# Expert weights of a mixture-of-experts layer loaded in transfers of 1 MB in place of 2 MB

## The chip, the cores and the metric

The kernel runs on one core of a Trainium2 chip. The metric is the device time of one execution in microseconds; the median of three runs before the change is 1462.79 us (1462.68 to 1463.17). Engines are called as in the profile: PE is TensorE's matmuls, PEld its weight loads, DVE is VectorE, ACT ScalarE, POOL GpSimd, SP SyncE, whose queue issues every data transfer of this kernel; SPq and PEq are the instruction sequencers of SP and PE.

## What is computed

Two transformer blocks run on 256 tokens of 1024 features, all in float32. The first block mixes a short convolution, a gated delta rule and a stick-breaking attention, and ends with a dense feed-forward layer. The second has two kinds of attention and then a mixture of experts: 32 experts, of which each token takes 4. The change lies in the experts' part:

```python
def expert_block(args):
    xb, e = args
    hh = xb @ w1[e] + b1[e]                  # w1[e]: 1024 x 2048, 8 MB
    return swiglu_clamped(hh) @ w2[e] + b2[e]   # w2[e]: 1024 x 1024, 4 MB
```

The outputs of a token's 4 experts are summed with the router's gates. All 32 experts are used, so 32 times 12 MB of weights, 403 MB, have to come from device memory.

## The kernel before

The program is written by hand for each engine: what stands in one engine's function is its order, and semaphores tie the engines together.

**The experts' weights.** An expert has six pieces of 2 MB, each 128 partitions by 4096 numbers: pieces 0 to 3 are w1 (`r < 4`), pieces 4 and 5 are w2. `EXPERT_PIECES` (lines 51 to 54) lists all 192 of them in the order of loading; an expert's two w2 pieces come after the next expert's four w1 pieces. Piece number `n` of that list goes into buffer `n % 11` (`slot_of`, line 240; `NSLOT` is 11). Eight of the buffers lie in the tensor `low`, three in `high_part`, and the profile's rows name them so.

**SP, the loads.** `expert_piece` (line 383) issues the transfer of one piece, at line 387: 128 rows of 16 KB, with a semaphore of the buffer (`slot<s>_loaded`) that rises by 16 when all has landed. One piece is issued at line 379. The next ten (lines 391 to 410) are issued while the attention before the experts still runs, each as its buffer becomes free. The other 181 come from the loop at line 428: for each, `released` (line 420) makes SP wait until PE has done with the piece that lay in that buffer 11 places earlier in the list, and then the transfer is issued. SP does these waits and transfers strictly in order.

**PE, the use.** Tokens are handled in passes of 32 per expert; an expert has one pass or more, a number known at run time only. `up_pass` (line 1300) multiplies by w1 in `up1` (line 1269): for each of the four pieces it waits for the buffer (`loaded(kk)`, line 1350), then does 8 matmuls of 512 columns, 4 for each half `b` of the piece, and signals `wused` after pieces 0 to 2 and `w1` after piece 3. After the first half of piece 0 come 4 matmuls for the bias (line 1280). `down_pass` (line 1315) does the same with w2 in `down1` (line 1286): 16 matmuls of 256 columns for each of two pieces, with the signals `w2_half` and `w2`. The order is: up of expert j, then down of expert j - 1 (lines 1375 to 1379). In the profile, each of these float32 matmuls stands as two, so a w1 piece has 16 rows of line 1275 and a w2 piece 32 of line 1292.

The last two pieces of the list are the w2 pieces of expert 31. After its `down1` come the last `scatter`, the normalisation on ACT and DVE, and the two transfers of the output (line 439).

```python
            of_last, of_expert = None, None
            for n in range(NSLOT, 6 * NE):
                j, r = EXPERT_PIECES[n - NSLOT]
                ...
                released(last, r)
                expert_piece(e, n)
```

Of the kernel before, what the change touches and what calls it, by code (L numbers as in the profile page):

```python
# [28 lines left out]
NPIECE = 4096  # L29
PIN, PADA, PMO, PUP, PDN, PIN2, POUT = 7, 12, 2, 11, 6, 6, 2  # L30
NSLOT1, NLOW, NSLOT = 4, 8, 11
# [15 lines left out]
assert len(PIECE_OF) + len(SIDE) == len(PIECES)  # L47
NPMAX = 64
NE = 32

EXPERT_PIECES = [(0, r) for r in range(6)] + [(1, r) for r in range(5)]
for _j in range(2, NE):
# [23 lines left out]
def first_block_and_moe(nc, consts, vecs, stream, bada, rows, natb, w1, w2, b1, b2, x, out):  # L76
    ctx = ExitStack()
    with ctx:
# [9 lines left out]
        def S(name):  # L88
            if name not in sems:
                sems[name] = ctx.enter_context(nc.semaphore(name))  # L90
            return sems[name]
# [148 lines left out]
        def slot_of(n):  # L240

            s = n % NSLOT
            return ring[:, s, :] if s < NLOW else at((base + 4096, CST + NLASTING, SM + 248)[s - NLOW], NPIECE)
# [35 lines left out]
        slot_base = [len(names.split()) for names in IN_SLOT] + [0] * (NSLOT - NSLOT1 - 1) + [len(SIDE)]  # L279
# [43 lines left out]
        def _(sp):  # L323
# [52 lines left out]
            for piece_ in (("in2", 4), ("in2", 3), ("out", 0)):  # L376
                load(N_OF[piece_])
            sp.wait_ge(S("ada"), SIDE[-1] + 1)
            sp.dma_start(slot_of(NSLOT - 1), w2[2:3].rearrange("a p n -> (a p) n")).then_inc(S(f"slot{NSLOT - 1}_loaded"), 16)
            for piece_ in (("in2", 5), ("out", 1)):  # L380
                load(N_OF[piece_])

            def expert_piece(e, n):

                r = EXPERT_PIECES[n][1]
                src = w1[bass.ds(4 * e + r, 1)] if r < 4 else w2[bass.ds(2 * e + r - 4, 1)]
                sp.dma_start(slot_of(n), src.rearrange("a p n -> (a p) n"))\
                  .then_inc(S(f"slot{n % NSLOT}_loaded"), 16)

            sp.wait_ge(*used(N_OF["in2", 5]))  # L390
            expert_piece(0, 2)
# [25 lines left out]

                return sp.value_load(passes[0:1, 72 + NE + j:73 + NE + j], min_val=0, max_val=NPMAX - 1)

            def released(last, r):  # L420

                if r < 3:
                    sp.wait_ge(S("wused"), 3 * last + r + 1)
                else:
                    sp.wait_ge(S(("w1", "w2_half", "w2")[r - 3]), last + 1)

            of_last, of_expert = None, None
            for n in range(NSLOT, 6 * NE):
                j, r = EXPERT_PIECES[n - NSLOT]
                if of_last != j:  # L430
                    last, of_last = last_pass(j), j
                turn = EXPERT_PIECES[n][0]
                if of_expert != turn:
                    e, of_expert = expert_in_turn(turn), turn
                released(last, r)
                expert_piece(e, n)
            for t in range(T):
                sp.wait_ge(S("x5"), t + 1)
                sp.dma_start(out[:, 1024 * t:1024 * t + 1024], X[:, t, :]).then_inc(S("stored"), 16)
# [149 lines left out]
        def _(pe):  # L589
# [14 lines left out]
            for k in range(KC):  # L604
# [4 lines left out]
                last = mm(flat[0:8, 2048:2304], WAB[:, k, 0:8], XLO[:, k, :], start=False, stop=(k == KC - 1))  # L609
# [5 lines left out]
            for t in range(T):  # L615
                last = mm(flat[:, 2560 + 8 * t:2560 + 8 * t + 8], AB[0:16, 128 * t:128 * t + 128], PAIR[0:16], start=True, stop=True)
# [11 lines left out]
            for m in range(M8):  # L628
                last = mm(flat[:, 3072 + 128 * m:3072 + 128 * m + 128], A8[:, m:m + 1].broadcast_to([P, P]), upto,
                          start=True, stop=True)  # L630
# [3 lines left out]
            for m in range(M8):  # L634
                for b in range(2):
                    kt = KT[:, chunk(m, b)]
                    last = mm(flat[tile(b, m)[0], 2560 + GCH * m:2560 + GCH * m + GCH], kt, kt, start=True, stop=True)
# [3 lines left out]
            for m in range(M8):  # L641
                t, h = divmod(m, NH)
                last = nc.tensor.transpose(flat[:, 3072 + 128 * m:3072 + 128 * m + 128],
                                           KT[:, L * h + P * t:L * h + P * t + P], ident)
# [4 lines left out]
            for m in range(M8):  # L649
                for b in range(2):  # L650
                    r, c = tile(b, m)
                    last = mm(flat[r, 2048 + GCH * m:2048 + GCH * m + GCH], XIT[r, c], ident[r, r], start=True, stop=True)
# [49 lines left out]
            for m in range(M8):  # L702
                t, h = divmod(m, NH)
                last = nc.tensor.transpose(flat[:, 3072 + 128 * m:3072 + 128 * m + 128],
                                           VT[:, L * h + P * t:L * h + P * t + P], ident)
# [3 lines left out]
            for m in range(M8):  # L709
                t, h = divmod(m, NH)  # L710
                last = mm(flat[:, 2560 + m:2560 + m + 1], SQ[:, L * h + P * t:L * h + P * t + P], ones[:, 0:1], start=True, stop=True)
# [12 lines left out]
            for m in range(M8):  # L724
                for b in range(2):
                    last = mm(flat[tile(b, m)[0], 2560 + GCH * m:2560 + GCH * m + GCH], KT[:, chunk(m, b)], QT[:, chunk(m, b)],
                              start=True, stop=True)
# [9 lines left out]
            for m in range(M8):  # L737
                for b in range(2):
                    r, c = tile(b, m)
                    last = mm(flat[r, 2048 + 256 * m:2048 + 256 * m + 256], XIT[r, c], VK[r, 256 * m:256 * m + 256], start=True, stop=True)  # L740
# [9 lines left out]
            for h in range(NH):  # L750
                last = mm(flat[:, 2048 + 128 * h:2048 + 128 * h + 128], KD[lower, feat(h)], U[lower, feat(h)], start=True, stop=True)
            last.then_inc(*signal("b0"))
            for h in range(NH):
                mm(flat[:, 3072 + 128 * h:3072 + 128 * h + 128], NW[upper, feat(h)], KD[upper, feat(h)], start=True, stop=True)
                last = mm(flat[:, 3584 + 128 * h:3584 + 128 * h + 128], NW[lower, feat(NH + h)], KD[lower, feat(NH + h)], start=True, stop=True)
            last.then_inc(*signal("a12"))
            for m in range(M8):
                last = mm(flat[:, 2560 + GCH * m:2560 + GCH * m + GCH], NW[upper, feat(m)], ATM[upper, GCH * m:GCH * m + GCH],
                          start=True, stop=True)
# [24 lines left out]
            for t in range(T):  # L784
                for h in range(NH):
                    for b in range(2):
                        r, c = tile(b, NH * t + h)
                        last = mm(flat[r, 1024 + 512 * t + 128 * h:1024 + 512 * t + 128 * h + 128], ATM[r, c], U[r, feat(NH * t + h)],
                                  start=(h == 0), stop=False, skip_group_check=True)
            pe.wait_ge(*step("s1"))  # L790
            for h in range(NH):
                m = NH + h
                last = mm(flat[:, 2048 + GCH * h:2048 + GCH * h + GCH], NW[lower, feat(m)], ATM[lower, GCH * m:GCH * m + GCH],
                          start=True, stop=True)
# [162 lines left out]
            for j in range(PDN):  # L957
                n = N_OF["dn", j]
# [5 lines left out]
                for k in ks:  # L964
                    for t in range(T):
                        for g in (gh, gl):
                            for h in range(2):
                                o = 1024 * (k % 4) + 512 * h
                                last = mm(bank(2 * t + h), g[:, k, 128 * t:128 * t + 128], wh[:, o:o + 512],  # L969
                                          start=(k == 0 and g is gh), stop=False)  # L970
                last.then_inc(S("hi_used"), 1)
                pe.wait_ge(S("lo_ready"), i + 1)
                for t in range(T):
                    for h in range(2):
                        for k in ks:
                            o = 1024 * (k % 4) + 512 * h
                            last = mm(bank(2 * t + h), gh[:, k, 128 * t:128 * t + 128], wl[:, o:o + 512],
                                      start=False, stop=(k == 2 * PUP - 1))
# [206 lines left out]
            for b, evacuated in enumerate(("hT_dve", "hT_act")):  # L1185
                pe.wait_ge(S(evacuated), 2 * 1 + T)
                for k in range(4 * b, 4 * b + 4):
                    q = k % 4
                    last = mm(flat[32 * q:32 * q + 32, 2048:2304], wr[:, k, :], HT[:, k, :], start=(b == 0), stop=(b == 1))
# [5 lines left out]
            for t in range(T):  # L1195
                last = mm(flat[:, 2560 + 32 * t:2560 + 32 * t + 32], LP[:, 128 * t:128 * t + 128], STACK, start=True, stop=True)
            last.then_inc(*signal("lg"))
            for k in range(4, KC):
                last = nc.tensor.transpose(flat[:, 128 * k:128 * k + 128], HT[:, k, 0:128], ident)
# [69 lines left out]
            def up1(loaded):  # L1269

                for kk in range(4):
                    wp = loaded(kk)
                    for b in range(2):
                        for q in range(4):
                            last = mm(flat[32 * q:32 * q + 32, 2048:2560], XG[:, b, 32 * kk:32 * kk + 32],  # L1275
                                      wp[:, 2048 * b + 512 * q:2048 * b + 512 * q + 512],
                                      start=(kk == 0 and b == 0), stop=(kk == 3 and b == 1))
                        if kk == 0 and b == 0:
                            for q in range(4):
                                mm(flat[32 * q:32 * q + 32, 2048:2560], OHB[0:3 * NE, :], B1P[0:3 * NE, 512 * q:512 * q + 512],  # L1280
                                   start=False, stop=False)
                    if kk < 3:
                        last.then_inc(S("wused"), 1)
                last.then_inc(S("w1"), 1)

            def down1(loaded):

                for c in range(KC):
                    if c % 4 == 0:
                        wp = loaded(4 + c // 4)  # L1290
                    for q in range(4):
                        last = mm(flat[32 * q:32 * q + 32, 2816:3072],  # L1292
                                  AT[:, 128 * (c % 2) + 32 * (c // 2):128 * (c % 2) + 32 * (c // 2) + 32],
                                  wp[:, 1024 * (c % 4) + 256 * q:1024 * (c % 4) + 256 * q + 256],
                                  start=(c == 0), stop=(c == KC - 1))
                    if c == 3:
                        last.then_inc(S("w2_half"), 1)
                last.then_inc(S("w2"), 1)

            def up_pass(p, loaded):  # L1300
# [36 lines left out]
            for q in range(4):  # L1337
                t, h = divmod(q, 2)
                r = slice(32 * q, 32 * q + 32)
# [4 lines left out]

            def loader(j):

                def loaded(r):
                    n = PLACE[j, r]
                    s = n % NSLOT
                    pe.wait_ge(S(f"slot{s}_loaded"), 16 * (slot_base[s] + n // NSLOT + 1))  # L1350
                    return slot_of(n)

                return loaded
# [1293 lines left out]
```

## Time and profile before

| | |
|---|---|
| median of the runs | 1462.79 us |
| the profiled execution's own time | 1464.81 us |
| its span in the profile | 1463.0 us |
| PE busy | 1318.0 us, 90% of the span |
| DVE, ACT busy | 533.2 us, 400.8 us |
| data moved | 508.74 MB, mean 348 GB/s |
| transfers of expert weights (`in_w`) | 192 of 2048 KB |

Busy time is a share over the whole span, and matmuls are pipelined, so a PE at 90% need not be what sets the end. The share of the transfer engines ("DMA", a mean over 16 of them) and the rate in GB/s are given for 40 equal slices of the span, of 36.6 us each. The profiled execution took 2.0 us longer than the median of the runs; 1.8 us of its own time lie outside its span.

### The profile page before, as it was taken

What the parts mean: (1) busy time and instruction counts of PE and PEld (TensorE: products, weight loads), DVE (VectorE), ACT (ScalarE), POOL (GpSimd) and SP (SyncE); (2) the same over time, 40 slices, a digit from 0 to 9 for tenths busy, and PEclk for the clock granted to TensorE, in tenths of its full rate; (3) what the DMA queues carried; (4) which work ended last, traced back from release to release, by engine and by line L of the source; (5) the groups of instructions that cost most, each with busy time, mean ns of one, the idle gap of its engine ahead of it and who ended that gap; (6) DMA issues with size and microseconds to landing.
All of it is one profiled execution on the core that took longest, in us unless ns stands there. A gap on an engine that the chain in (4) does not pass through costs nothing.

```text
span 1463.0 us, 32870 instructions
## 1 busy us (share of the span) xinstructions
PE 1318.0 (90%) x13170; PEld 792.2 (54%) x13170; DVE 533.2 (36%) x1088; ACT 400.8 (27%) x744; POOL 0.2 (0%) x4
## 2 busy tenths in 40 slices
PE   9999999999999989899999899877997879978796
PEld 8998689997688653343434334323442324333242
DVE  6843668884597751112111121111211211111122
ACT  6734445542456641111111111011110111111111
POOL 0000000000000000000000000000000000000000
PEclk9999999999999989999999999999999999999998
DMA  8431985544863589999999999999999999999995
GB/s 362 174 116 59 402 328 198 197 191 172 297 278 116 224 365 385 428 428 427 427 427 427 428 427 427 426 428 429 427 426 427 428 428 427 425 428 428 429 426 217
DMA packets 36383, 508.74 MB, mean 348 GB/s; under 512 B 4064, under 2 KB 4192, under 8 KB 5472
## 3 DMA queue, kind: packets, MB, share of 16 engines
q1 hardware_dynamic: 36288, 507.34, 83.3%
q8 instruction: 75, 1.23, 0.3%
q14 instruction: 20, 0.16, 0.0%
HBM read 506.28 MB, written 1.05 MB: 347 GB/s over the span
## 4 chain that ended last, share of the span: by engine, by line
PE 62%; DMA 25%; ACT 5%; DVE 5%; issue 3%; SPq 0%; DVEq 0%; ACTq 0%
PE acc L1275 19%; DMA low<-in_w 16%; PE acc L506 9%; PE acc L1292 8%; DMA high_part<-in_w 7%; PE acc L1265 3%; PE acc L1250 3%; PE acc L969 2%; PE acc L1007 2%; PE acc L544 2%; DMA low<-in_stream 2%; PE acc L1257 1%; PE acc L545 1%; ACT high_part L1876 1%; PE acc L889 1%
## 5 line engine op out<-in xcount | busy, mean ns | idle before, releaser
L1275 PE MATMUL acc<-low,high_part 128*32 128x512 f32 x2384 | 284.3, 605 | 46.3 <-DMA low<-in_w 32.7
L2457 DVE TENSOR_SCALAR high_part<-acc 128x256 f32<-128x256 f32 x53 | 22.5, 425 | 514.4 <-PE acc L1275 514.4
L1275 PEld LDWEIGHTS acc<-low,high_part 128*32 128x32 f32 x2384 | 83.8, 111 | 203.6 <-issue 145.5
L1292 PE MATMUL acc<-low,high_part 128*32 128x256 f32 x2624 | 155.4, 387 | 8.3 <-DMA low<-in_w 8.3
L1874 ACT ACTIVATE high_part<-high_part 128x256 f32<-128x256 f32 x53 | 22.1, 417 | 470.5 <-DVE high_part L2457 470.5
L1460 DVE TENSOR_TENSOR w_lo<-low,w_hi 128x4096 fp32r<-128x4096 f32 (+1 forms) x30 | 130.5, 4353 | 35.8 <-ACT w_hi L1454 35.4
L1275 PE MATMUL acc<-high_part 128*32 128x512 f32 x1008 | 121.1, 607 | 22.0 <-DMA high_part<-in_w 18.5
L1292 PEld LDWEIGHTS acc<-low,high_part 128*32 128x32 f32 x2624 | 81.7, 111 | 74.4 <-DMA low<-in_w 11.2
L1454 ACT ACTIVATE w_hi<-low 128x4096 fp32r<-128x4096 f32 (+1 forms) x28 | 99.8, 3568 | 52.5 <-DMA low<-in_stream 43.0
L1265 PE MATMUL acc<-high_part 32*128 32x256 f32 x864 | 78.7, 433 | 14.4 <-ACT high_part L1891 11.5
L1275 PEld LDWEIGHTS acc<-high_part 128*32 128x32 f32 x1008 | 36.9, 111 | 90.8 <-issue 60.8
L506 PE MATMUL acc<-x_hi,w_hi 128*128 128x256 f32 x352 | 85.6, 285 | 0.1
L506 PE MATMUL acc<-x_lo,w_hi 128*128 128x256 f32 x352 | 85.2, 283 | 0.0
L2496 DVE COPY high_part<-high_part 128x256 f32 x53 | 15.6, 294 | 165.8 <-PE acc L1265 165.8
L1891 ACT ACTIVATE high_part<-acc 128x256 f32<-128x256 f32 x53 | 20.4, 384 | 183.6 <-PE acc L1292 183.6
L506 PEld LDWEIGHTS acc<-x_hi,w_hi 128*128 128x128 f32 x352 | 67.8, 193 | 0.4 <-DVE x_lo L1488 0.3
L506 PEld LDWEIGHTS acc<-x_lo,w_hi 128*128 128x128 f32 x352 | 67.7, 192 | 0.0
L1250 PE MATMUL acc<-high_part 128*32 128x256 f32 x864 | 62.5, 405 | 0.0
L1265 PEld LDWEIGHTS acc<-high_part 32*128 32x128 f32 x864 | 35.4, 187 | 42.7 <-ACT high_part L1891 23.9
L1250 PEld LDWEIGHTS acc<-high_part 128*32 128x32 f32 x864 | 33.6, 118 | 43.1 <-issue 36.0
L1257 PE MATMUL acc<-high_part 128*128 128x128 f32 x108 | 23.9, 304 | 27.0 <-ACT high_part L1876 26.4
L1292 PE MATMUL acc<-high_part 128*32 128x256 f32 x768 | 46.5, 391 | 1.9 <-DMA high_part<-in_w 1.9
(497 smaller groups left out, 1810.2 us busy)
## 6 DMA issues: line engine op xcount, KB each, us to landing
low<-in_w SPq DMA_DIRECT2D x141, 2048.0 KB, 35.7
high_part<-in_w SPq DMA_DIRECT2D x51, 2048.0 KB, 34.2
low<-in_stream SPq DMA_DIRECT2D x41, 2048.0 KB, 8.0
high_part<-in_stream SPq DMA_DIRECT2D x4, 2048.0 KB, 12.1
high_part<-in_natb SPq DMA_DIRECT2D x1, 2048.0 KB, 13.3
high_part<-in_rows SPq DMA_DIRECT2D x1, 1536.0 KB, 14.0
high_part<-in_x SPq DMA_DIRECT2D x2, 512.0 KB, 4.5
low<-in_stream SPq DMA_DIRECT2D x1, 1024.0 KB, 5.5
```

What stands on the lines that cost most here:

```text
L506: return nc.tensor.matmul(o, w[:, k, cols], x[:, k, :], **flags)
L544: return nc.tensor.matmul(o, w[:, k, cols], x[:, k, :], skip_group_check=True, **flags)
L969: last = mm(bank(2 * t + h), g[:, k, 128 * t:128 * t + 128], wh[:, o:o + 512], start=(k == 0 and g is gh), stop=False)
L1007: return mm(o, w[:, k, cols], x[:, k, :], skip_group_check=True, **flags)
L1250: last = mm(flat[32 * q:32 * q + 32, 3072:3328], SEL[:, t, :], H2R[:, t, 256 * q:256 * q + 256], start=(t == 0), stop=(t == T - 1))
L1257: last = nc.tensor.transpose(flat[:, 3584 + 128 * b:3584 + 128 * b + 128], GS[:, 128 * b:128 * b + 128], ident)
L1265: last = mm(flat[:, o:o + 256], SGT[r, 128 * t:128 * t + 128], YS[r, :], start=False, stop=False, skip_group_check=True)
L1275: last = mm(flat[32 * q:32 * q + 32, 2048:2560], XG[:, b, 32 * kk:32 * kk + 32], wp[:, 2048 * b + 512 * q:2048 * b + 512 * q + 512], start ...
L1292: last = mm(flat[32 * q:32 * q + 32, 2816:3072], AT[:, 128 * (c % 2) + 32 * (c // 2):128 * (c % 2) + 32 * (c // 2) + 32], wp[:, 1024 * (c ...
L1454: eng.activation(HI[i % 2][:, 0:w], slot[:, 0:w], ACT.Copy).then_inc(S("hi_act"), 1)
L1460: v.tensor_tensor(LO[s][:, 0:w], ring[:, s, 0:w], HI[i % 2][:, 0:w].bitcast(F32), ALU.subtract).then_inc(S("lo_ready"), 1)
L2457: ts(GLU, flat[:, 2048:2304], 7.0, None, ALU.min).then_inc(S("glu"), 1)
```

## The change

Each piece is loaded as two halves of 128 rows by 8 KB: `HALF_A` is the first 2048 numbers of each partition's row, `HALF_B` the last 2048. In device memory, the rows of a half start 16 KB apart. The second half has a semaphore of its own, `slot<s>_rest`. SP issues each half when PE has done with that half of the piece 11 places earlier, and PE waits for each half ahead of its first use: a w1 half is used by 4 matmuls, a w2 half by 8. PE's `wused` rises 7 times a pass in place of 3, and `w2_part` takes the place of `w2_half`, 3 times a pass.

```diff
+HALF_A, HALF_B = slice(0, NPIECE // 2), slice(NPIECE // 2, NPIECE)
...
+            def expert_half(e, n, half, signal):
+
+                r = EXPERT_PIECES[n][1]
+                src = w1[bass.ds(4 * e + r, 1), :, half] if r < 4 else w2[bass.ds(2 * e + r - 4, 1), :, half]
+                sp.dma_start(slot_of(n)[:, half], src.rearrange("a p n -> (a p) n")).then_inc(S(signal), 16)
+
             def expert_piece(e, n):
 
-                r = EXPERT_PIECES[n][1]
-                src = w1[bass.ds(4 * e + r, 1)] if r < 4 else w2[bass.ds(2 * e + r - 4, 1)]
-                sp.dma_start(slot_of(n), src.rearrange("a p n -> (a p) n"))\
-                  .then_inc(S(f"slot{n % NSLOT}_loaded"), 16)
+                expert_half(e, n, HALF_A, f"slot{n % NSLOT}_loaded")
+                expert_half(e, n, HALF_B, f"slot{n % NSLOT}_rest")
...
-            def released(last, r):
-
-                if r < 3:
-                    sp.wait_ge(S("wused"), 3 * last + r + 1)
+            def released(last, r, h):
+
+                if r < 3 or (r == 3 and h == 0):
+                    sp.wait_ge(S("wused"), 7 * last + 2 * r + h + 1)
+                elif r == 3:
+                    sp.wait_ge(S("w1"), last + 1)
+                elif r == 4 or h == 0:
+                    sp.wait_ge(S("w2_part"), 3 * last + 2 * (r - 4) + h + 1)
                 else:
-                    sp.wait_ge(S(("w1", "w2_half", "w2")[r - 3]), last + 1)
+                    sp.wait_ge(S("w2"), last + 1)
...
-                released(last, r)
-                expert_piece(e, n)
+                released(last, r, 0)
+                expert_half(e, n, HALF_A, f"slot{n % NSLOT}_loaded")
+                released(last, r, 1)
+                expert_half(e, n, HALF_B, f"slot{n % NSLOT}_rest")
...
                 for kk in range(4):
-                    wp = loaded(kk)
                     for b in range(2):
+                        wp = loaded(kk, b)
...
-                    if c % 4 == 0:
-                        wp = loaded(4 + c // 4)
+                    if c % 2 == 0:
+                        wp = loaded(4 + c // 4, c // 2 % 2)
...
-                    if c == 3:
-                        last.then_inc(S("w2_half"), 1)
+                    if c in (1, 3, 5):
+                        last.then_inc(S("w2_part"), 1)
```

The order of the instructions shows it at two places. On SP, the start of the loop of 181 pieces, before (an ISA row is register work, here with the wait in front of a transfer):

```order
L414 TENSOR_LOAD passes
L414 ISA x2
L423 ISA
L387 ISA [waits wused]
L387 DMA low<-in_w 128x4096
L423 REGISTER_ALU
```

and with the change, where the first piece takes two waits and two transfers:

```order
L420 TENSOR_LOAD passes
L420 ISA x2
L429 ISA
L389 ISA [waits wused]
L389 DMA low<-in_w 128x2048
L429 REGISTER_ALU
L389 ISA [waits wused]
L389 DMA low<-in_w 128x2048
```

SP's program grows from 806 rows to 1383 by this. On PE, the last expert's `down1`, before:

```order
L1292 MATMUL acc<-low,high_part 32x256 [waits slot3_loaded,at_in]
L1292 MATMUL acc<-low,high_part 32x256 x15
L1292 MATMUL acc<-low,high_part 32x256 [waits slot4_loaded]
L1292 MATMUL acc<-low,high_part 32x256 x15
L1367 REGISTER_ALU
```

and with the change:

```order
L1304 MATMUL acc<-low,high_part 32x256 [waits slot3_loaded,at_in]
L1304 MATMUL acc<-low,high_part 32x256 x7
L1304 MATMUL acc<-low,high_part 32x256 [waits slot3_rest]
L1304 MATMUL acc<-low,high_part 32x256 x7
L1304 MATMUL acc<-low,high_part 32x256 [waits slot4_loaded]
L1304 MATMUL acc<-low,high_part 32x256 x7
L1304 MATMUL acc<-low,high_part 32x256 [waits slot4_rest]
L1304 MATMUL acc<-low,high_part 32x256 x7
L1382 REGISTER_ALU
```

The matmuls and their order are the same; the two waits have become four, each carried by a matmul.

## Rows read from the trace of the kernel before

**Rows 1.** The page's 40 slices of the span: transfer engines busy (tenths), and GB/s.
```profile
DMA  8431985544863589999999999999999999999995
GB/s 362 174 116 59 402 328 198 197 191 172 297 278 116 224 365 385 428 428 427 427 427 427 428 427 427 426 428 429 427 426 427 428 428 427 425 428 428 429 426 217
```

**Rows 2.** Stretches of the experts' stage: busy us of each engine, granted clock, DMA.
```profile
core 0: us, PE busy (x) PEld busy (x) DVE busy (x) ACT busy (x) POOL busy (x), PEclk, DMA share, GB/s
560.00:700.00 140.00, 126.58 (x1442) 54.01 (x1436) 26.43 (x90) 20.73 (x54) 0.00 (x0) 1.00 1.01 428
...
1300.00:1436.00 136.00, 114.21 (x1282) 46.38 (x1275) 22.37 (x75) 17.40 (x46) 0.00 (x0) 0.96 1.01 427
```

**Rows 3.** Line 387: durations in ns (min/median/max), first and last start, time to landing.
```profile
L387 SPq FUSED_REGOPS  x181: 46/46/71, 550.5 to 1405.0; - x181
L387 SPq DMA_DIRECT2D low<-in_w x141: 328/333/8151, 485.8 to 1405.1; - x141
...
DMA to landing us min/median/max: 7.5/35.4/51.6
```

**Rows 4.** Waits, us in total, times, longest: SP's over the span, PE's from 560 us.
```profile
SPq L387 <- PE acc L1275: 365.2, 110, 30.4
SPq L387 <- PE acc L1292: 254.4, 57, 22.2
...
PE acc L1275 <- DMA low<-in_w: 32.7, 14, 3.1
PE acc L1275 <- DMA high_part<-in_w: 18.5, 8, 3.0
PE acc L1292 <- DMA low<-in_w: 8.3, 6, 2.8
PE acc L1292 <- DMA high_part<-in_w: 1.9, 1, 1.9
```

**Rows 5.** Transfers, 900 to 1300 us: packets; for each queue packets, MB, share of 16 engines.
```profile
DMA packets 11736, 170.94 MB, mean 427 GB/s; under 512 B 1301, under 2 KB 1301, under 8 KB 1301
...
q1 hardware_dynamic: 11713, 170.60, 100.3%
q8 instruction: 19, 0.31, 0.3%
```

**Rows 6.** Transfers, 359 to 361.43 us (40 slices of 60.75 ns), within a 2 MB load.
```profile
GB/s 539 0 270 270 0 539 539 809 809 539 539 0 270 270 0 539 539 809 809 539 539 0 270 270 0 539 539 809 809 539 539 0 270 270 0 539 539 809 809 539
DMA packets 64, 1.05 MB, mean 432 GB/s; under 512 B 0, under 2 KB 0, under 8 KB 0
...
q1 hardware_dynamic: 64, 1.05, 100.6%
```

**Rows 7.** Transfers, 369.6 to 371.13 us (40 slices of 38.25 ns), within the one 1 MB load.
```profile
GB/s 0 428 0 643 428 428 643 428 0 428 214 643 428 428 857 428 0 428 214 643 428 428 857 428 0 428 214 643 428 428 857 428 0 428 214 643 428 428 857 428
DMA packets 78, 0.64 MB, mean 418 GB/s; under 512 B 0, under 2 KB 0, under 8 KB 0
...
q1 hardware_dynamic: 78, 0.64, 98.5%
```

**Rows 8.** Timeline at the first expert (start, length in us), PE's and SP's.
```profile
546.74 1.94 PE L1275 MATMUL acc<-low,high_part 128*32 128x512 f32 x8
548.44 0.65 PE L1280 MATMUL acc<-high_part 96*32 96x512 bf16 x4
548.87 6.69 PE L1275 MATMUL acc<-low,high_part 128*32 128x512 f32 x56
...
550.65 17.42 SPq L387 DMA_DIRECT2D low<-in_w  x8
```

**Rows 9.** Transfers, 535 to 575 us, in 40 slices of 1 us.
```profile
GB/s 4 197 98 426 328 492 459 295 393 393 434 393 246 33 33 0 164 197 360 360 459 475 361 459 426 426 442 426 410 442 410 442 442 393 442 475 377 442 426 426
```

**Rows 10.** Timeline at the end (start, length in us).
```profile
1443.38 1.93 PE L1292 MATMUL acc<-low,high_part 128*32 128x256 f32 x32
1448.11 3.34 PE L1292 MATMUL acc<-low,high_part 128*32 128x256 f32 x32 [2.80 <-DMA low<-in_w]
1451.53 0.38 ACT L1891 ACTIVATE high_part<-acc 128x256 f32<-128x256 f32 x1 [7.57 <-PE acc L1292]
```

**Rows 11.** The stretch of the last piece's matmuls; columns as in rows 2.
```profile
1448.10:1451.50 3.40, 3.34 (x32) 1.38 (x32) 0.00 (x0) 0.00 (x0) 0.00 (x0) 0.57 0.02 5
```

More of the change, by code:

```diff
@@ L378, in _ @@
             sp.wait_ge(S("ada"), SIDE[-1] + 1)
-            sp.dma_start(slot_of(NSLOT - 1), w2[2:3].rearrange("a p n -> (a p) n")).then_inc(S(f"slot{NSLOT - 1}_loaded"), 16)
+            for half, signal in ((HALF_A, f"slot{NSLOT - 1}_loaded"), (HALF_B, f"slot{NSLOT - 1}_rest")):
+                sp.dma_start(slot_of(NSLOT - 1)[:, half], w2[2:3, :, half].rearrange("a p n -> (a p) n")).then_inc(S(signal), 16)
             for piece_ in (("in2", 5), ("out", 1)):
                 load(N_OF[piece_])
+            def expert_half(e, n, half, signal):
+                r = EXPERT_PIECES[n][1]
+                src = w1[bass.ds(4 * e + r, 1), :, half] if r < 4 else w2[bass.ds(2 * e + r - 4, 1), :, half]
+                sp.dma_start(slot_of(n)[:, half], src.rearrange("a p n -> (a p) n")).then_inc(S(signal), 16)
             def expert_piece(e, n):
-                r = EXPERT_PIECES[n][1]
-                src = w1[bass.ds(4 * e + r, 1)] if r < 4 else w2[bass.ds(2 * e + r - 4, 1)]
-                sp.dma_start(slot_of(n), src.rearrange("a p n -> (a p) n"))\
-                  .then_inc(S(f"slot{n % NSLOT}_loaded"), 16)
+                expert_half(e, n, HALF_A, f"slot{n % NSLOT}_loaded")
+                expert_half(e, n, HALF_B, f"slot{n % NSLOT}_rest")
             sp.wait_ge(*used(N_OF["in2", 5]))
@@ L1281, in up1 @@
                                    start=False, stop=False)
-                    if kk < 3:
-                        last.then_inc(S("wused"), 1)
+                        if 2 * kk + b < 7:
+                            last.then_inc(S("wused"), 1)
                 last.then_inc(S("w1"), 1)
@@ L1345, in loader, with loaded @@
             def loader(j):
-                def loaded(r):
+                def loaded(r, h):
                     n = PLACE[j, r]
                     s = n % NSLOT
-                    pe.wait_ge(S(f"slot{s}_loaded"), 16 * (slot_base[s] + n // NSLOT + 1))
+                    if h == 0:
+                        pe.wait_ge(S(f"slot{s}_loaded"), 16 * (slot_base[s] + n // NSLOT + 1))
+                    else:
+                        pe.wait_ge(S(f"slot{s}_rest"), 16 * (n // NSLOT + 1))
                     return slot_of(n)
```

## Prediction

> **What bounds the kernel now.** I start from the page's slices [rows 1]. From the 17th slice on (585 us) the rate stands at 425 to 429 GB/s until the last slice, where it moved more or less freely before. The stretches say the same: from 560 to 1436 us the share of the 16 transfer engines is 1.01 in each, at 427 to 428 GB/s, while PE is busy 126.58 of 140 us in the first and 114.21 of 136 in the last [rows 2]. A share of one means that in this stage the transfers follow each other without a gap. The waits fit: SP sits 365.2 + 254.4 us waiting for PE to free a buffer, PE only some 61 us waiting for weights (32.7 + 18.5 + 8.3 + 1.9) [rows 4], and a transfer lands 35.4 us (median) after its issue [rows 3]. At 4.9 us for 2 MB (2.097 MB at 427 GB/s is 4.91 us) that is a line of seven transfers. So PE, SP, DVE and ACT all have slack, and the end of the experts' stage is: when the stream starts to flow without gaps, plus 181 pieces at 4.91 us, plus what PE does after the last piece has landed. 181 is the count of line 387's waits, first at 550.5, last at 1405.0 us [rows 3]. The change touches all three terms.
>
> **The start of the stream.** Between 547 and 553 us the rate falls to 33, 33, 0, 164 and 197 GB/s [rows 9]: the early loads are through, and the first of the 181 is issued only at 550.65 [rows 8], because it waits for the whole first w1 piece of the first expert. With halves it waits for the first 8 rows of line 1275, which end at 546.74 + 1.94 = 548.68; the bias matmuls and the second half come later [rows 8]. The first transfer leaves some 1.8 us earlier (550.65 - 548.68 = 1.97, less about 0.15 for signal and issue). The second half is then issued where the whole was before, at about 550.65, when the first still has half of its 2.45 us to run, so the stream stays full from there: **-1.8 us**. At worst it is nothing, if a straggling early load still occupies the engine that is last.
>
> **The end of the stream.** The last piece lands at 1448.11; PE then does 32 rows of line 1292 in 3.34 us, and ACT goes on at 1451.53 [rows 10]. The granted clock of this stretch is 0.57, thus mostly the lower level of 1.2 GHz, after PE had idled 2.80 us [rows 10, 11]; the same 32 rows took 1.93 us at 1443.38. With halves, 16 rows are left when the last byte lands: half of 3.34, **-1.7 us** if the clock is as low as before (PE still idles between halves), with -0.9 and -2.4 as ends (half of 1.93 saved; the rest at the higher clock: 3.34 - 0.97).
>
> **The stream itself.** Before, one transfer engine moves a piece as 8 packets of 16 KB and a semaphore write (nine packets: 11713 with 1301 tiny ones, one in nine [rows 5]). Now it has 16 packets of 8 KB and two semaphore writes. What does that cost? The trace has one load of exactly the new shape, 128 rows of 8 KB cut from rows of 16 KB (the last piece of the first block's w_down, 1024 KB). Inside it the pattern of starts repeats every 8 slices of 38.25 ns, so a packet of 8 KB follows the one before after 306 ns [rows 7]. Inside a 2 MB load before it, the pattern repeats every 10 slices of 60.75 ns: 607.5 ns for 16 KB [rows 6]. Two halves cost 612.0, so 4.5 ns more for each 16 KB, 8 times: 36 ns a piece. By the packets' own durations it is more: 1.53 us x 16 x 0.985 / 78 = 309 ns against 2.43 x 16 x 1.006 / 64 = 611 ns, 7 ns for each 16 KB, 56 to 59 a piece; a share over 100% in rows 5 and 6 shows that packets overlap a little, so the repeat is the better measure. For the second semaphore write there is no row. 4.91 us less 8 x 0.6075 = 4.86 leaves 50 ns a piece, of which the instruction loads on the same engines (0.3% of them [rows 5]) take 15; the other 35 ns hold the semaphore write and whatever else slows a long stream. Bounds: nothing, if those 35 ns are spent waiting for something shared that would swallow the new price; 59 + 35 = 94 ns, if they all belong to the transfer's end and come twice. I take 36 + 12 (a third of the 35) = 48 ns, nearest to the repeats, which are the cleanest rows. 181 x 0.048 = **+8.7 us**, the bounds 0 and +17.0.
>
> Here the Trainium skill speaks against the change. DMA: Bandwidth & Descriptors, in "Bandwidth" and "Anatomy of one DMA", has a fixed cost of about 2.0 us for every transfer beside the bytes, and lists 1 MB alone at 341 GB/s against 425 for 16 MB. If that came to light for each of the 181 added transfers, it would be +362 us. The trace before disagrees for 2 MB: transfers in line take 4.91 us each, which at 427 GB/s leaves no 2 us between them.
>
> **What costs nothing, and its cover.** SP issues 181 transfers more, 333 ns each, and 181 waits more at 46 ns of register work [rows 3]: 69 us, covered by its 620 us of waiting [rows 4]. An issue sometimes takes up to 8.15 us [rows 3], as if the queue took no more; with twice the transfers for the same bytes that will come oftener, but it happens when the line is full and so starves nothing. PE's added waits ride on matmuls (the order above) and meet data that has landed long ago, except where PE waits anyway. If PE got slower by this, the line of seven pieces is the cover. Freeing by halves hands SP a buffer's first half about 0.9 us earlier all along; the stream is already full, so it gives nothing after the start. SP's program is 577 rows longer; 19 instruction loads of 0.31 MB in 400 us [rows 5] make 16 KB each, some 0.6 us on one of 16 engines, and two or three more of them are spread over the engines: **+0.3 us** (0 to 1.5).
>
> **Sum.** +8.7 - 1.8 - 1.7 + 0.3 = +5.5 us. On the profiled execution, 1464.81, that is 1470.3; on the median of the runs, which is 2.0 us lower, 1462.79 + 5.5 = **1468.3 us**. A measurement of this kernel can tell about 0.2%, 2.9 us, from no change.
>
> **Rivals.**
> - *The price of packets is swallowed.* The 35 ns that a long stream loses on each piece speak for some waiting outside the packets; against it, the 8 KB load repeats at 306 ns with all engines at work. Then only start and end remain: -3.5 + 0.3 gives 1459.6 us, faster. The point from which it decides: with 3.2 us gained at the ends, 2.9 us faster needs a price under 0.3 us in all, 2 ns a piece.
> - *The price is near its lower row.* 2 to 33 ns a piece, 0.4 to 6.0 us less 3.2: 1460 to 1465.6 us, no change to be measured. The 36 ns of the repeats lie just over that, so it needs a stream that loses less with small packets than with large.
> - *Transfers have a fixed part that shows.* Beyond 94 ns each: by the skill's 2.0 us the kernel would take about 1820 us. Short of that, 0.1 to 0.2 us for every added transfer gives +18 to +36, 1478 to 1496 us. The line of seven speaks against it; for it, no row shows many 1 MB transfers in line.
> - *The stream runs dry.* A queue that takes a fixed number of transfers would hold half the bytes, some 20 us, while SP's longest wait is 30.4 us [rows 4]. But buffers that are free go out as the queue drains, and their bytes are as many as before. If it happened, each such wait could cost up to 30.4 - 20 = 10 us; two to five of them on top of the forecast give 1488 to 1518 us.
>
> **How the numbers follow.** Forecast (33 to 94 ns a piece, 1465.6 to 1476.6): 0.67. Price near its lower row: 0.15. Swallowed: 0.10. A fixed part that shows: 0.05. Stream dry: 0.03. Slower by over 0.2%: 0.67 + 0.05 + 0.03 = 0.75; within: 0.15; faster: 0.10. The range leaves out most of the swallowed case, the two dear ones, and the top of the forecast: 1462 to 1475 us. Alone, the forecast's own range is 1466 to 1474.
>
> **What would show it.** Right: in the stretches from 560 us on, a share still at 1.00 or 1.01, with the rate at 422 to 424 GB/s in place of 427; 8 KB packets repeating at 306 to 309 ns; the first of the looped transfers issued near 548.8; 16 rows of line 1304 after the last landing, in about 1.7 us. The last landing should come some 7 us later than 1448.1. Wrong: a rate that stays at 427 (the price is swallowed), or falls below 418 (a fixed part shows); or slices under a share of 0.95 after 560 us, which would be a stream run dry.

## The result, and the profile after

| | before | changed |
|---|---|---|
| median of the runs, us | 1462.74 (1462.40 to 1463.17) | 1476.24 (1474.18 to 1477.80) |
| ratio | | 1.0090, 95% interval 1.0077 to 1.0104 |
| the profiled execution's own time, us | 1464.81 | 1477.21 |
| span, us | 1463.0 | 1475.4 |

The change made the kernel slower, by 13.5 us where 5.5 were forecast. The direction was right; the size was not, and the stated range ended at 1475.

The page's slices of the changed kernel, to be held against [rows 1]: from the 16th slice on the rate stands again, now at 418 to 422 GB/s.

```profile
DMA  8431985444862789999999999999999999999995
GB/s 359 172 116 65 392 344 207 184 171 177 331 270 79 273 342 418 421 420 422 421 421 420 421 421 421 421 421 422 421 420 421 420 422 421 420 421 421 422 420 215
```

The stretches of the experts' stage, as in [rows 2]: busy time of each engine, granted clock, share of the transfer engines, GB/s.

```profile
560.00:700.00 140.00, 127.05 (x1448) 54.24 (x1444) 26.41 (x90) 20.55 (x53) 0.00 (x0) 1.00 1.01 421
...
1300.00:1436.00 136.00, 113.17 (x1288) 45.92 (x1289) 21.99 (x75) 17.29 (x45) 0.00 (x0) 0.96 1.01 421
```

The share is 1.01 as before, and PE has the same slack. So nothing ran dry and nothing new waits on PE's side; the same engines, always busy, moved 421 GB/s in place of 427. That answers to the first sign that the prediction named, and is dearer than the 422 to 424 it expected.

For a finer price, the transfers of the weights' queue over one long stretch, 560 to 1436 us (packets, MB, share of 16 engines). Before:

```profile
q1 hardware_dynamic: 25648, 373.53, 100.3%
```

and changed:

```profile
DMA packets 50577, 368.69 MB, mean 421 GB/s; under 512 B 5616, under 2 KB 5616, under 8 KB 5616
...
q1 hardware_dynamic: 50519, 367.87, 101.0%
```

A piece of 2.097 MB took 2.097152 x 876 / 373.53 = 4.918 us, and now 4.994: 76 ns more, 13.7 us over 181 pieces.

The start, on SP and PE, as in [rows 8]:

```profile
546.61 1.94 PE L1287 MATMUL acc<-low,high_part 128*32 128x512 f32 x8
548.32 0.65 PE L1292 MATMUL acc<-high_part 96*32 96x512 bf16 x4
548.75 1.34 PE L1287 MATMUL acc<-low,high_part 128*32 128x512 f32 x6
...
548.77 2.73 SPq L389 DMA_DIRECT2D low<-in_w  x3
```

The first transfer of the loop leaves 2.16 us after PE's first matmul (548.77 - 546.61), where it was 3.91 before (550.65 - 546.74): 1.75 us earlier, as forecast. And the end, as in [rows 10], with the granted clock of its stretches behind it:

```profile
1460.94 1.94 PE L1304 MATMUL acc<-low,high_part 128*32 128x256 f32 x16 [1.39 <-DMA low<-in_w]
1462.94 0.38 ACT L1906 ACTIVATE high_part<-acc 128x256 f32<-128x256 f32 x1 [8.02 <-PE acc L1304]
...
1463.38 2.56 PE L1277 MATMUL acc<-high_part 32*128 32x256 f32 x16 [0.50 <-ACT high_part L1906]
...
1471.11 1.54 SPq L451 DMA_DIRECT2D out<-high_part  x2
```

```profile
1460.90:1463.00 2.10, 1.94 (x16) 0.59 (x16) 0.00 (x0) 0.06 (x1) 0.00 (x0) 0.50 0.03 8
1463.00:1466.00 3.00, 2.47 (x16) 1.03 (x16) 0.00 (x0) 1.81 (x3) 0.00 (x0) 0.50 0.00 0
```

The last piece's last matmuls begin at 1460.94, 12.8 us later than the 1448.11 of before, and the output is issued 10.17 us after that, where it was 10.54 (1458.65 - 1448.11). Before, the last matmuls are followed by

```profile
1451.96 1.51 PE L1265 MATMUL acc<-high_part 32*128 32x256 f32 x16 [0.51 <-ACT high_part L1891]
1458.65 1.54 SPq L439 DMA_DIRECT2D out<-high_part  x2
```

The span's growth is thus 12.8 - 0.4 = 12.4 us.

### The profile page after: what moved, and what is told of

It reads as the page before. It is cut to its first block, busy times and chain, and to the rows that moved or that the text cites. A ratio compares the mean times of both kernels' runs of the same rounds, so it can differ in the third digit from the quotient of the medians.

```text
span 1475.4 us, 33634 instructions
## 1 busy us (share of the span) xinstructions
PE 1328.3 (90%) x13170; PEld 788.8 (53%) x13170; DVE 533.4 (36%) x1088; ACT 400.6 (27%) x744; POOL 0.2 (0%) x4
## 3 DMA queue, kind: packets, MB, share of 16 engines
HBM read 506.28 MB, written 1.05 MB: 344 GB/s over the span
## 4 chain that ended last, share of the span: by engine, by line
PE 43%; SPq 24%; DMA 19%; DVE 5%; issue 4%; ACT 4%; DVEq 0%; ACTq 0%
SPq L389 22%; DMA low<-in_w 12%; PE acc L1287 9%; PE acc L518 9%; DMA high_part<-in_w 6%; PE acc L1304 3%; PE acc L981 2%; PE acc L1019 2%; PE acc L556 2%; DMA low<-in_stream 2%; PE acc L1262 1%; PE acc L1277 1%; PE acc L557 1%; PE acc L901 1%; PE acc L989 1%
## 5 line engine op out<-in xcount | busy, mean ns | idle before, releaser
L1287 PE MATMUL acc<-low,high_part 128*32 128x512 f32 x2384 | 292.0, 613 | 44.9 <-DMA low<-in_w 31.3
L1262 PEld LDWEIGHTS acc<-high_part 128*32 128x32 f32 x864 | 33.7, 119 | 44.6 <-issue 37.7
## 6 DMA issues: line engine op xcount, KB each, us to landing
low<-in_w SPq DMA_DIRECT2D x282, 1024.0 KB, 26.5
high_part<-in_w SPq DMA_DIRECT2D x102, 1024.0 KB, 26.5
high_part<-in_natb SPq DMA_DIRECT2D x1, 2048.0 KB, 13.7
```

Of the source, the lines that this page charges most:

```text
L1262: last = mm(flat[32 * q:32 * q + 32, 3072:3328], SEL[:, t, :], H2R[:, t, 256 * q:256 * q + 256], start=(t == 0), stop=(t == T - 1))
```

## Experiments

Two kinds of theory stood for the 76 ns a piece. **Packets**: a piece is now 16 packets on each engine in place of 8, and each has a fixed price. **Transfers**: a piece is now two transfers, with two semaphore writes, two issues, two waits. The halves' rows, 16 KB apart in device memory, were a third.

**Packets of 8 KB, one transfer a piece.** The kernel before, with the two halves of each piece laid apart in memory so that one transfer has to move rows of 8 KB.

```diff
-                sp.dma_start(slot_of(n), src.rearrange("a p n -> (a p) n"))\
+                sp.dma_start(three(slot_of(n), PARTS), src.rearrange("a h p n -> (a p) h n"))\
...
+PARTS = 2
```

> The kernel before, with one thing changed: each 2 MB transfer moves 256 packets of 8 KB in place of 128 of 16 KB (the halves of a piece lie apart in device memory, one transfer and one semaphore a piece, waits and releases as before). Between 560 and 1436 us the kernel before moved 373.53 MB and the changed one 367.87: 4.918 and 4.994 us a piece, 76 ns apart. Theory (the packets cost it, about 9 ns for each of 8 added): some 70 of the 76 ns show here, 181 x 0.070 = +12.7, with no gain at the start or the end: 1475 us. Rival (the second transfer with its semaphore and issue costs it): 1462.7 us, and 373.5 MB in that stretch.

1477.28 us, ratio 1.0098 (1.0081 to 1.0115), 14.0 us over the kernel before in the runs beside it, where 12.7 were expected. Over 560 to 1436 us:

```profile
DMA packets 47778, 368.75 MB, mean 421 GB/s; under 512 B 2808, under 2 KB 2808, under 8 KB 2808
...
q1 hardware_dynamic: 47726, 367.98, 100.9%
```

4.992 us a piece, 74 of the 76 ns, with half of the changed kernel's semaphore writes (2808 tiny packets against 5616). The transfers as such are left with some 2 ns, no more than this measure can tell.

**Packets of 4 KB.** The same kernel with `PARTS = 4`.

> As the run with 8 KB packets, now 512 packets of 4 KB in one 2 MB transfer: 24 more on each engine than before. Theory (a fixed price for each packet, 9 ns): 24 x 9 = 216 ns a piece, x 181 = +39, 1502 us. Rival (transfer and semaphore): 1462.7 us. A third way, in which a long stream only loses a share of the bytes' time, would give the same as with 8 KB packets.

1504.88 us, ratio 1.0287 (1.0270 to 1.0304).

```profile
DMA packets 90053, 358.21 MB, mean 409 GB/s; under 512 B 2733, under 2 KB 2733, under 8 KB 90003
...
q1 hardware_dynamic: 90003, 357.47, 102.2%
```

5.139 us a piece, 221 ns over before for 24 more packets: 9.2 ns each, as 74 / 8 = 9.3 with 8 KB. The price is one for each packet, the same at 4 KB as at 8 KB; the third way falls too.

**The loads alone.** Two transfers a piece, with waits and releases by whole pieces.

```diff
+                for half, signal in ((HALF_A, f"slot{n % NSLOT}_loaded"), (HALF_B, f"slot{n % NSLOT}_rest")):
+                    sp.dma_start(slot_of(n)[:, half], src.rearrange("a p n -> (a p) n")).then_inc(S(signal), 16)
...
                     pe.wait_ge(S(f"slot{s}_loaded"), 16 * (slot_base[s] + n // NSLOT + 1))
+                    pe.wait_ge(S(f"slot{s}_rest"), 16 * (n // NSLOT + 1))
```

> The changed loads alone: two 1 MB transfers a piece, but SP waits for the whole piece's release and PE waits for both halves ahead of the first use, as before. Theory (stream price only, waits free): the stream costs the changed kernel's 13.7 us, and the start (1.9 us: first looped transfer issued at 548.77 in place of 550.65) and the end (0.4 us) are not gained: 1462.7 + 13.7 + 0.5 = 1477 to 1478.5 us. Rival (the waits and releases by halves cost something of their own): under 1475 us.

1476.51 us, ratio 1.0091 (1.0074 to 1.0108): the changed kernel's time. The rival falls, since it asked for under 1475. The expectation is missed by half a microsecond: the 2.3 us that I had put to the two ends don't show, but the interval is 2.5 us wide on either side, so this run neither finds nor excludes them. Its stream moves 367.84 MB in the stretch, as the changed one. At the start, it waits as the kernel before did: the first transfer is issued 3.83 us after PE's first matmul. But that matmul came 1.5 us earlier in this execution than in the one before the change:

```profile
545.22 1.94 PE L1277 MATMUL acc<-low,high_part 128*32 128x512 f32 x8
...
549.05 4.27 SPq L390 DMA_DIRECT2D low<-in_w  x6
```

**Halves without gaps in memory.** The changed kernel, each half a block of 1 MB of its own.

```diff
-                src = w1[bass.ds(4 * e + r, 1), :, half] if r < 4 else w2[bass.ds(2 * e + r - 4, 1), :, half]
+                src = w1[bass.ds(4 * e + r, 1), h] if r < 4 else w2[bass.ds(2 * e + r - 4, 1), h]
```

> The changed kernel, but each half lies as 1 MB without gaps in device memory, where the rows of a half started 16 KB apart. Theory (price of packets): same as the changed kernel, 1476 us, 368 MB between 560 and 1436 us. Rival (reading 8 KB out of each 16 KB costs it): the stream as before the change, 1460 to 1464 us.

1476.13 us, ratio 1.0093 (1.0076 to 1.0110), 367.86 MB in the stretch. The distance of the rows in memory is not it. This run's profile also has another end, though its program does the same there:

```profile
1460.54 1.07 PE L1306 MATMUL acc<-low,high_part 128*32 128x256 f32 x16 [1.38 <-DMA low<-in_w]
...
1462.11 1.51 PE L1279 MATMUL acc<-high_part 32*128 32x256 f32 x16 [0.50 <-ACT high_part L1908]
...
1468.80 1.54 SPq L453 DMA_DIRECT2D out<-high_part  x2
```

```profile
1460.50:1462.00 1.50, 1.07 (x16) 0.42 (x16) 0.00 (x0) 0.32 (x1) 0.00 (x0) 1.00 0.00 0
```

At a granted clock of 1.00 (2.4 GHz) the 16 rows take 1.07 us and the scatter 1.51, against 1.94 and 2.56 at 0.50 (1.2 GHz) in the changed kernel's profile; from the last matmuls to the output it is 8.26 us in place of 10.17. So what halves win at the end hangs on where the clock stands then: 0.4 us in the one profile, 10.54 - 8.26 = 2.3 in the other. The larger figure sets a high clock against the low one of before. A whole last piece met the high clock too, in the run with packets of 8 KB (1.00 in the stretch of these rows):

```profile
1461.14 1.93 PE L1293 MATMUL acc<-low,high_part 128*32 128x256 f32 x32 [2.90 <-DMA low<-in_w]
...
1470.26 1.55 SPq L440 DMA_DIRECT2D out<-high_part  x2
```

That is 9.12 us to the output, so that with the same clock on both sides halves win 0.9 us.

**Halves at the two ends only.** Whole transfers, but the loop's first piece and the very last one in halves.

```diff
+HALVED = (NSLOT, 6 * NE - 1)
...
+                if n in HALVED:
+                    released(last, r, 0)
+                    expert_half(e, n, HALF_A, f"slot{n % NSLOT}_loaded")
+                    released(last, r, 1)
+                    expert_half(e, n, HALF_B, f"slot{n % NSLOT}_rest")
+                else:
+                    released(last, r, 1)
+                    expert_piece(e, n)
```

> Whole 2 MB transfers again, and only two of the 192 pieces in halves: the first one of the loop (waited for by halves of its buffer) and the very last one. Theory (the halves cost by their packets and gain only at the two ends): stream as before, 373.5 MB between 560 and 1436 us; start 1.8 us earlier, after the last landing 0.4 to 2 us less: 1459.5 to 1461 us. Rival (the releases and waits by halves, which stay in this kernel, cost the stream something): over 1463 us.

1461.52 us, ratio 0.9988 (0.9979 to 0.9997): 1.8 us faster than before (1463.29 in the runs beside it), less than the 2.2 to 3.8 expected. The stream is that of before, 373.33 MB, although PE signals seven times a pass in this kernel too: the signals cost the stream nothing that shows.

**Each end by itself.** `HALVED` with one of the two.

> Only the first piece of the loop in halves. Theory: the stream starts 1.8 us earlier and nothing else changes: 1461 us. Rival (another load is late there, so that nothing is gained): as before, 1462.7.

> Only the very last piece in halves. Theory: 16 rows of matmuls in place of 32 after the last landing; 1.7 us less if the clock comes back as it did before the change, 0.4 us if it stays low through the scatter as in the changed kernel: 1461 to 1462.4 us. Rival (PE's added wait or the smaller transfers in the tail cost something): 1463 us or more.

Start only: 1462.34 us, ratio 0.9995 (0.9986 to 1.0005). End only: 1462.51 us, ratio 0.9992 (0.9982 to 1.0001). Neither stands clear of 1, so these two runs don't split the gain between the ends, though their medians add up to it (0.95 and 0.78 us below 1463.29). The profile of the second shows the mechanism at the end, again at the full clock: two halves of 16 rows, the output 8.26 us after the last begins.

```profile
1446.22 1.07 PE L1307 MATMUL acc<-low,high_part 128*32 128x256 f32 x16 [0.43 <-DMA low<-in_w]
...
1448.67 1.07 PE L1307 MATMUL acc<-low,high_part 128*32 128x256 f32 x16 [1.38 <-DMA low<-in_w]
...
1456.93 1.54 SPq L454 DMA_DIRECT2D out<-high_part  x2
```

**The other way: fewer packets.** If each packet costs 9 ns, larger ones should win. On top of the ends, two neighbouring pieces of one expert come as one transfer of 4 MB with rows of 32 KB, wherever their two buffers lie side by side in `low`; SP then waits until the second of the two buffers is free.

```diff
+                elif n + 1 in PAIRED:
+                    j, r = EXPERT_PIECES[n + 1 - NSLOT]
...
+                    released(last, r, 1)
+                    expert_half(e, n, slice(0, 2 * NPIECE), f"slot{n % NSLOT}_loaded")
```

> As the kernel with halves at the two ends only, and in addition 57 pairs of neighbouring pieces of one expert, where their two buffers lie side by side, come as one transfer of 4 MB with rows of 32 KB (the weights laid out so that they are contiguous). Theory (about 9 ns for each packet): a pair saves 8 packets on each engine and a semaphore write, 74 ns, 57 x 0.074 = 4.2 us less than the kernel with ends only: 1455.5 to 1457 us. Rival 1 (the transfers are cut into packets of 16 KB all the same): same as ends only. Rival 2 (a pair is freed only with its second piece, so the stream runs dry in places): slower than ends only, with slices below 427 GB/s.

1459.45 us, ratio 0.9972 (0.9961 to 0.9983), the fastest kernel of this study: 3.8 us under before, 2.1 under the one with ends only. There were 56 such transfers, not 57. The 1455.5 to 1457 us expected were missed. Both the theory and the second rival showed, the rival in one place; its stretches:

```profile
670.00:690.00 20.00, 18.74 (x192) 7.46 (x188) 4.23 (x15) 3.11 (x8) 0.00 (x0) 1.00 0.87 359
...
700.00:1430.00 730.00, 630.30 (x7263) 270.68 (x7256) 123.73 (x419) 97.43 (x252) 0.00 (x0) 0.97 1.01 430
```

From 700 us on the rate is 430 GB/s. Over 700 to 1430 us its queue moved

```profile
q1 hardware_dynamic: 14746, 312.99, 100.2%
```

against, with the ends only,

```profile
q1 hardware_dynamic: 21371, 311.32, 100.3%
```

which is 4.891 and 4.918 us a piece, 26 ns less on the mean; some 181 x 0.026 = 4.7 us in all. That the packets are a third fewer shows that a row of 32 KB moves as one packet, so the first rival falls; and as 94 of the 149 pieces in this stretch came in 47 pairs, a pair saved some 83 ns, beside the 74 expected. Of the 4.7 us, about 20 x (1 - 359 / 430) = 3.3 us are lost again between 670 and 690 us, where SP waits up to 31.2 us for the second buffer of a pair while PE goes through an expert with several passes:

```profile
SPq L404 <- PE acc L1313: 67.1, 11, 31.2
```

In the kernel before, the first piece of that pair left at 654.73 us and only the second had to wait through PE's passes; as a pair both left at 684.92, so one piece less stood in line. It isn't the length of the wait alone: a wait of 32.1 us between 980 and 1060 us left no slice of the stream under 420 GB/s. That pair would better have been two transfers, which was not tried.

## Why the prediction was wrong

By its own terms, on the profiled executions (5.5 us forecast, 12.4 measured):

- **What bounds the kernel: right.** The stream of transfers has no gap from 560 us on, before and after, and every nanosecond a piece is paid 181 times. Undoing the waits (the loads alone) or the memory layout changed nothing that these runs can tell; packets alone brought the whole loss.
- **The price of the stream: the step that failed.** Forecast +8.7 us (48 ns a piece), measured +13.7 (76 ns). The prediction had two measures for two 8 KB packets against one of 16 KB, 4.5 ns from the repeat of the starts in a load by itself [rows 6, 7], 7 ns from the packets' own durations, and took the smaller, because "the repeat is the better measure". It was the worse one: in the long stream it is 9.3 ns. The second slip was what to do with the 35 ns a piece that no row explained. I counted a third of them as the price of a second transfer's end. The run with one semaphore and small packets has nearly the whole loss, so they were not the transfer's but the packets': 35 ns over 8 packets are 4.4 each, and 8 more at 4.5 + 4.4 make 71 of the 76. The packets' own durations bear this out. In the loads by themselves, a packet of 16 KB took 611 ns and one of 8 KB 309; from 560 to 1436 us, their mean durations were 615.6 ns before and 314.0 with the change, some 5 ns more at either size. So a part of the price shows only in the long stream; why it does not show in a load by itself (skew between the engines, or other work on the memory) was not tried and stays open.
- **The bounds** of that term, 0 and +17.0, held it. The forecast's own case ran to 1476.6 us, and 1476.24 lies in it, but I cut the range at 1475 to leave out "the top of the forecast". An unknown with no row near it deserved its whole upper half.
- **The start: mechanism right, size within the noise.** The first transfer left 1.75 us earlier, counted from PE's first matmul, as said. What the stream won by it is less sure. Up to 563 us the queue had moved 131.80 MB against 131.25, 0.55 MB more, which at 427 GB/s is 1.3 us, and 13.7 - 0.4 - 12.4 leaves 0.9; 1.8 were forecast. But the loads alone, without any gain at the start, had moved 131.88 MB by then, because that execution came to the experts 1.5 us sooner. That first matmul moves from one profile to the next (545.2 to 547.2 us) by as much as was to be won, so these figures neither show the 1.8 us nor refute them. The prediction had named a straggling early load as what could eat a part; no run singled it out.
- **The end: mechanism right, size given by the clock.** 16 rows were left in place of 32. The prediction took the low clock for these rows and no change in what follows them. In the profiled execution the clock stayed at 0.50 through the scatter too, which took 2.56 us in place of 1.51: 1.4 us won on the matmuls, 1.05 given back. In the four other profiles with a halved last piece (halves without gaps, both ends, the end alone, pairs) the output came 8.26 us after the last matmuls began, 2.3 less than before; most of that is the clock, since a whole piece at the high clock needed 9.12.
- **What costs nothing: right.** SP's doubled issues, PE's doubled waits and the seven signals a pass cost nothing that these runs can see. The +0.3 us for instruction loads is not seen either: in the stretch from 560 to 1436 us there were 42 of 16 KB against 43 and, on a second queue, 16 of 8 KB against 10.
- **The rivals.** Swallowed, and near its lower row: refuted by the run with small packets. A fixed part for each transfer: at most some 2 ns of it. The Trainium skill's 2.0 us for a transfer (DMA: Bandwidth & Descriptors, "Anatomy of one DMA", where it is fitted to transfers issued from GpSimd, not from SP as here) stays hidden with 1 MB in line as with 2 MB: 4.994 us a piece leave no room for it. Stream dry: not with halves; with pairs it came, at one wait of 31.2 us.

The same page has, in "Why small descriptors are slow", a fixed overhead of about 3 cycles for each packet, at the 850 MHz it gives for the fabric an estimate of 3.5 ns, and counts packing several rows into one packet as worth it only for rows of up to 256 bytes. The direction agrees; the runs measured 9.2 to 9.3 ns, and at 8 KB it was worth 0.9% of the whole kernel, since the engines had no other slack.

## What to carry to other kernels

Where a row of transfers has no gap, count the packets: the bytes of one contiguous row set their number, and each cost some 9 ns of its engine here, at 4 KB as at 8 KB, so rows should be as long as buffers and releases allow. Split only the transfer whose arrival or departure someone waits for, here the first of the stream and the last, and leave the rest whole. A price for a long stream is read in a long stream; a load by itself showed 4.5 to 7 of the 9.3 ns here.

## What I had not expected of the hardware

In the changed kernel, an issue on SP takes 1.6 us (median) where it took 0.33 [rows 3], and a weight load lands 26.5 us after its issue where it was 35.4:

```profile
L389 SPq DMA_DIRECT2D low<-in_w x282: 327/1592/6885, 485.5 to 1431.4; - x141
...
DMA to landing us min/median/max: 5.1/26.5/31.1
```

At 2.5 us for 1 MB that is a line of ten to eleven transfers, and at 31.1 us, the longest, of twelve. SP stands while the queue takes no more; its waiting for PE fell from 620 us [rows 4] to 91. What fills the queue is neither bytes nor a fixed number of transfers. When an issue that had been held up (one of over 0.7 us) was through, ten transfers (median) had yet to land, of 1 MB in packets of 8 KB as of the 2 MB in packets of 16 KB of before, where it happened 20 times; both have 8 packets on each engine. In the two runs with 2 MB in smaller packets it was six with 16 packets of 8 KB on each engine and four with 32 of 4 KB; an issue took 3.8 and 4.1 us there (medians), and the longest times to landing were 37.7 and 29.3 us. So the packets in line count; how many the queue takes stays open, since ten times 8, six times 16 and four times 32 are 80, 96 and 128. The profile's chain even puts 24% of the span on SP's queue, though SP holds nothing up: while it stands, the engines behind it are all at work.

TensorE's clock at the end was not the same from one profile to the next, although PE did the same work in the same order and had idled 1.4 us before the last piece in both: it moved the output by 1.9 us (10.17 and 8.26 us after the last matmuls begin) between the changed kernel and the one with halves laid apart. With whole pieces PE idled 2.7 to 3.0 us there, and the 32 rows took 3.3 to 3.6 us in four profiles and 1.93 in one. What a change wins in such a tail is therefore no fixed number.
